# Moving the output copy of a bidirectional RWKV-7 scan from VectorE to ScalarE, with the sum over directions made in the gate stage

## The chip, the cores and the metric

The kernel runs on one core of a Trainium2 chip. The metric is the device time of one execution in microseconds (us). PE is TensorE (PEld its weight loads), DVE is VectorE, ACT ScalarE, POOL GpSimd and SP SyncE, which here issues nearly all DMAs. Each engine works through its own queue in order; semaphores tie the queues to each other.

## What is computed

The whole program is two layers over 1280 tokens (1024 and 256) of width 1024 in fp32: neighbourhood attention with its feed-forward block, then a bidirectional RWKV-7 mixer with its feed-forward block. The change touches only two stages of the RWKV-7 mixer, the scan and the gate. Of the reference, this is what they compute:

```python
def _wkv7_step(S, inp):
    r_t, w_t, k_t, v_t, aa_t, bb_t = inp
    sa = jnp.einsum('zbhij,zbhj->zbhi', S, aa_t)
    S = S * w_t[..., None, :] + sa[..., :, None] * bb_t[..., None, :] + v_t[..., :, None] * k_t[..., None, :]
    y = jnp.einsum('zbhij,zbhj->zbhi', S, r_t)
    return S, y
...
    _, ys = lax.scan(_wkv7_step, S0, seq)
    y = jnp.sum(_flip_bwd(jnp.moveaxis(ys, 0, 2)), axis=0)
    mean = jnp.mean(y, axis=-1, keepdims=True)
    var = jnp.mean(jnp.square(y - mean), axis=-1, keepdims=True)
    yn = ((y - mean) * lax.rsqrt(var + GN_EPS)).reshape(b, t, d) * ln_w.astype(f32) + ln_b.astype(f32)
    ...
    out = ((yn + bonus.reshape(b, t, d)) * g.astype(f32)).astype(h.dtype) @ w_o
```

The axis z is the direction (0 forward, 1 backward). The outputs of both directions are added, and the sum is then centred and normalised per head.

## The kernel before

The program is a row of phases with a barrier between them. The scan is `rwkv_scan` (buffers `sc_`), the gate stage `rwkv_gate` (buffers `rg_`).

**The scan.** It does not go token by token but in chunks of C = 64 tokens. Heads are taken in pairs (8 pairs, 128 partitions). A group G is four chunks of one head pair (W = 256 tokens), in both directions at once: direction 0 at column block j, direction 1 at block 4 - j, so a pair has NS = 5 groups and the scan NG = 40. Everything is software-pipelined by a fixed order: every engine runs the same loop over I = -3 ... 39 and s = 0 ... 3 (a "step"). In step s of iteration I the state chain of group I advances by one chunk; beside it the triangular inverse of group I+1 is built by products `inverse(I + 1, n)`, n = 3s, 3s+1, 3s+2, and the inputs of groups I+2 and I+3 are prepared.

One step of the chain is: `x_product` (PE), `x_copy` (ACT), `u_product` (PE, L1659), `u_copy` (ACT, L1784), `s_product` (PE, L1666), `state_out` (DVE, L1951 and L1958), and then the next `x_product`. The output y of the chunk before is made by `y_product(g - 1)` (PE, L1678 and L1680) right behind `x_product`. PE's order within a step is x, y, inverse(3s), u, then `lora` (s = 0) or `turn` (s = 2), inverse(3s+1), s, then `gram` or `turn` or `bonus`, inverse(3s+2).

Four tiles share two PSUM banks, `chain_ps[:, 0]` and `chain_ps[:, 1]`: x and s in the first, y in the second, and u in both (L1440 to L1443). So `u_product` and `y_product` wait until y of the chunk before has left PSUM:

```python
                    if 4 * G + s >= 1:
                        pe.wait_ge(d_y, 4 * G + s)
```

y is taken out by `y_out` on DVE (L1972, L1974). For the first half of a pair's chunks (j < 2, and s < 2 at j = 2) it is a copy into `yt`, the buffer of the whole pair; in the second half, where the other direction has been over these columns, it is an addition to what stands there. `y_out` comes first in DVE's step, then `level_out(3s)` and `level_out(3s+1)`, which take the inverse products out (L1940 adds, L1915 and L1917 transpose), then `state_out`. What DVE does at the end of each step stands ahead of the next step's `y_out`: at the end of s = 0 and s = 1 `gram_out` and `level_out(3s+2)`, at the end of s = 1 `sums` too (two cumulative sums, L1832 and L1833), at the end of s = 2 `bonus_rows`, `keys` and `inverse_init`, at the end of s = 3 `queries`, `bonus_out` and `inverse_init`. ACT takes the inverse's P products out by `p_copy` (L1763).

SP's queue issues in iteration I the eight loads of group I + 4, which wait for DVE and POOL to be through with group I + 2 (L1496). After the fifth group of a pair it stores `yt[:, p % 2]`, 640 KB, to the scratch tensor `ysc`; `yt` has two slots.

**The gate stage.** For each of the 8 pairs and each of three column ranges (512, 512, 256 tokens; 24 units) PE makes a centring product of y by the matrix `centre` (L2136), the sums of squares (L2145), two accumulating products for the gate (L2156, L2157), and spreads the inverse roots over the partitions (L2168). ACT squares and scales, DVE combines. SP loads `yt` and `bt`, three slots each, one pair per load.

Of the kernel before, what the change touches and what calls it, by code (L numbers as in the profile page):

```python
# [19 lines left out]
P = 128  # L20
# [1353 lines left out]
def rwkv_scan(nc, rkvl, kks, w0, w2, a0, a2, k_a, r_k, ysc, bsc, consts):  # L1374
# [7 lines left out]
    with Phase(nc, "sc") as ph:  # L1382
# [33 lines left out]
        rec = ph.sb("rec", [P, 4, Z, U, 6, C])  # L1416
        yt = ph.sb("yt", [P, 2, T])
        bt = ph.sb("bt", [P, 2, T])
# [28 lines left out]
        s_in, v_in = ph.sems("s_in", 2), ph.sems("v_in", 4)  # L1447
        y_stored, b_stored = ph.sems("y_stored", 2), ph.sems("b_stored", 2)
        pe_low, pe_bonus, pe_x, pe_u, pe_s, pe_y = (ph.sem(x) for x in ("pe_low", "pe_bonus", "pe_x", "pe_u", "pe_s", "pe_y"))
# [3 lines left out]
        a_pt, a_turn = ph.sems("a_pt", Z), ph.sems("a_turn", Z)  # L1453
        d_start, d_cum, d_run, d_tb, d_rec, d_bonus, d_two, d_sn, d_st, d_y = (
            ph.sem(x) for x in ("d_start", "d_cum", "d_run", "d_tb", "d_rec", "d_bonus", "d_two", "d_sn", "d_st", "d_y"))
        d_bm, d_gram, d_first, d_t, d_r = (ph.sems(x, Z) for x in ("d_bm", "d_gram", "d_first", "d_t", "d_r"))
# [9 lines left out]
        def group(G):  # L1466
            return 0 <= G < NG
# [11 lines left out]
        with nc.Block() as block:  # L1479
            @block.sync  # L1480
            def _(sp):
# [9 lines left out]
                def load(G):  # L1491
# [14 lines left out]
                    for z in range(Z):  # L1506
                        c = col_of(z, j)
                        sp.dma_start(vb[:, G % 4, z], rkvl[:, 2 * KT + p, c:c + W]).then_inc(v_in[G % 4], 16)

                for I in range(-4, NG):  # L1510
                    if group(I + 4):
                        load(I + 4)
                    if I >= 2 and I % NS == 2:
                        p = I // NS
                        sp.wait_ge(d_bonus, (p + 1) * NS)
                        sp.wait_ge(g_bt, (p + 1) * 2)
                        sp.wait_ge(d_two, p + 1)
                        sp.dma_start(bsc[:, p], bt[:, p % 2]).then_inc(b_stored[p % 2], 16)
                    if I > 0 and I % NS == 0:
                        p = I // NS - 1  # L1520
                        sp.wait_ge(d_y, (p + 1) * NC)
                        sp.dma_start(ysc[:, p], yt[:, p % 2]).then_inc(y_stored[p % 2], 16)
                p = PAIRS - 1
                sp.wait_ge(d_y, PAIRS * NC)
                sp.dma_start(ysc[:, p], yt[:, p % 2]).then_inc(y_stored[p % 2], 16)
                for s in range(2):
                    sp.wait_ge(y_stored[s], 16 * PAIRS // 2)
                    sp.wait_ge(b_stored[s], 16 * PAIRS // 2)

            @block.tensor  # L1530
            def _(pe):
# [118 lines left out]
                def u_product(G, s):  # L1650
                    pe.wait_ge(a_x, 4 * G + s + 1)
                    if 4 * G + s >= 1:
                        pe.wait_ge(d_y, 4 * G + s)
                    if s == 0:
                        for z in range(Z):
                            pe.wait_ge(d_t[z], 5 * G + 5)
                    for z in range(Z):
                        for h, rows in enumerate(halves):
                            last = nc.tensor.matmul(u_ps[rows, z], rf[side(h, z), G % 3, z, s], xs[side(h, z), z], start=True, stop=True)  # L1659
                    last.then_inc(pe_u, 1)  # L1660
# [8 lines left out]
                def y_product(g):  # L1669
                    if g < 0:  # L1670
                        return
                    G, s = divmod(g, U)
                    pe.wait_ge(g_st, g + 1)
                    if g >= 1:
                        pe.wait_ge(d_y, g)
                    for z in range(Z):
                        for rows in halves:
                            nc.tensor.matmul(y_ps[rows, z], st[rows, g % 2, z], rec[rows, G % 4, z, unit(z, s), 4], start=True, stop=False)  # L1678
                        for h, rows in enumerate(halves):
                            last = nc.tensor.matmul(y_ps[rows, z], tv[:, G % 2, h, s, z], nr[:, G % 3, z, h, s], start=False, stop=True)  # L1680
                    last.then_inc(pe_y, 1)
# [35 lines left out]
            def _(act):  # L1717
# [58 lines left out]
                def x_copy(g):  # L1776
                    act.wait_ge(pe_x, g + 1)
                    nc.scalar.activation(xs[:], x_ps, ACT.Copy).then_inc(a_x, 1)

                def u_copy(g):  # L1780
# [4 lines left out]
                    last.then_inc(a_u, 1)  # L1785

                for I in range(-3, NG):
                    for s in range(U):
                        if group(I):
                            x_copy(4 * I + s)  # L1790
                        p_copy(I + 1, 3 * s)
                        if group(I):
# [11 lines left out]
                        if s == 2 and group(I + 1):  # L1804
                            turn_copy(I + 1, 0)
                        p_copy(I + 1, 3 * s + 2)

            @block.vector
            def _(dve):
# [150 lines left out]

                def y_out(g):
                    if g < 0:
                        return
                    G, s = divmod(g, U)
                    p, j = divmod(G, NS)
                    dve.wait_ge(pe_y, g + 1)
                    if j == 0 and s == 0 and p >= 2:
                        dve.wait_ge(y_stored[p % 2], 16 * (p // 2))
                    c0, c1 = (col_of(z, j) + unit(z, s) * C for z in range(Z))
                    dst = strided(yt[:, p % 2], c0, [[c1 - c0, Z], [1, C]])  # L1970
                    if j < 2 or (j == 2 and s < 2):
                        nc.vector.tensor_copy(dst, y_ps).then_inc(d_y, 1)  # L1972
                    else:
                        nc.vector.tensor_tensor(dst, y_ps, dst, ALU.add).then_inc(d_y, 1)  # L1974

                for I in range(-3, NG):
                    for s in range(U):
                        g = 4 * I + s
                        if group(I):
                            y_out(g - 1)  # L1980
                        level_out(I + 1, 3 * s)
# [14 lines left out]
                        if s >= 2 and group(I + 2):  # L1996
                            inverse_init(I + 2, s - 2)
                y_out(4 * NG - 1)

# [75 lines left out]
def rwkv_gate(nc, ysc, bsc, rkvl, g2, ln_w, ln_b, consts, oh, ol):  # L2075
# [5 lines left out]
    with Phase(nc, "rg") as ph:  # L2081
# [6 lines left out]
        prm = ph.sb("prm", [P, 2, KT])  # L2088
        yt = ph.sb("yt", [P, 3, T])
        bt = ph.sb("bt", [P, 3, T])  # L2090
# [12 lines left out]
        with nc.Block() as block:  # L2103
# [24 lines left out]
            def _(pe):  # L2128
                def centre_unit(u):
                    p, g = units[u]  # L2130
                    t0, n = TOK_GROUPS[g]
                    if g == 0:
                        pe.wait_ge(y_in[p % 3], 16 * (p // 3 + 1))
                    if u >= 2:
                        pe.wait_ge(weighted, u - 1)
                    nc.tensor.matmul(cen[:, u % 2, 0:n], centre[:], yt[:, p % 3, t0:t0 + n], start=True, stop=True).then_inc(centred, 1)  # L2136

# [177 lines left out]
def trunk(nc, a, y):  # L2315
# [7 lines left out]
    rkvl = scratch("rkvl", (P, 3 * KT + 4, T))  # L2323
    ysc, bsc, kks = (scratch(x, (P, KT, T)) for x in ("ysc", "bsc", "kks"))

# [65 lines left out]
```

## Time and profile before

| | us |
|---|---|
| median of 3 runs | 5274.54 |
| lowest and highest of them | 5259.55, 5296.69 |
| the profiled execution | 5293.9 |
| its span in the trace | 5292.1 |
| stretch of the scan with 36 full groups | 2593.1 to 3910.5 |
| last y out of PSUM in the scan | 3983.1 |
| gate stage, from its first product | 3996.1 |

The sum of the prediction is made against the profiled execution and carried over to the median. A row of a table of groups gives the line, the engine, the operation, what is written and what is read, the count, the busy time with the mean of one, and the idle time of the engine in front of these instructions. A row of a timeline gives start and duration in us; what stands in square brackets is how long the engine had been idle and whom it waited for. Where a wait is for more than one semaphore, the row names what came last. A fp32 product is recorded as two or more MATMUL instructions.

### The profile page before, as it was taken

What the parts mean: (1) busy time and instruction counts of PE and PEld (TensorE: products, weight loads), DVE (VectorE), ACT (ScalarE), POOL (GpSimd) and SP (SyncE); (2) the same over time, 40 slices, a digit from 0 to 9 for tenths busy, and PEclk for the clock granted to TensorE, in tenths of its full rate; (3) what the DMA queues carried; (4) which work ended last, traced back from release to release, by engine and by line L of the source; (5) the groups of instructions that cost most, each with busy time, mean ns of one, the idle gap of its engine ahead of it and who ended that gap; (6) DMA issues with size and microseconds to landing.
All of it is one profiled execution on the core that took longest, in us unless ns stands there. A gap on an engine that the chain in (4) does not pass through costs nothing. (4 is left out here: it accounts for less than half of the span.)

```text
span 5292.1 us, 97295 instructions
## 1 busy us (share of the span) xinstructions
PE 4522.3 (85%) x41944; PEld 3688.9 (70%) x41944; DVE 2327.5 (44%) x4101; ACT 1369.9 (26%) x2742; POOL 1366.0 (26%) x954
## 2 busy tenths in 40 slices
PE   2999798999999969886666777777678899999997
PEld 1788667888888858675555565555564588888886
DVE  3011262351524331431777777777762224243341
ACT  1111273210111123441333333333331121111110
POOL 2111132211111241110544444444431121111110
PEclk6999899999999979897788778778885799999998
DMA  3212333113131222123111111111102221312214
GB/s 121 65 54 75 94 102 101 58 39 117 39 104 50 79 62 77 55 78 90 49 37 47 52 37 52 41 48 47 37 22 92 60 96 36 99 57 67 89 40 162
DMA packets 391574, 360.93 MB, mean 68 GB/s; under 512 B 61264, under 2 KB 358480, under 8 KB 390000
## 3 DMA queue, kind: packets, MB, share of 16 engines
q1 hardware_dynamic: 379312, 344.26, 21.1%
q10 hardware_dynamic: 11840, 10.49, 0.6%
q8 instruction: 333, 5.46, 0.4%
q14 instruction: 89, 0.73, 0.0%
HBM read 252.44 MB, written 102.24 MB: 67 GB/s over the span
## 5 line engine op out<-in xcount | busy, mean ns | idle before, releaser
L422 POOL TENSOR_TENSOR f_wlow<-f_raw,f_whigh 128x1024 fp32r<-128x1024 f32 (+1 forms) x152 | 360.0, 2368 | 1672.4 <-ACT f_whigh L493 1672.4
L478 PE MATMUL f_ps<-fx_hh,f_whigh 128*128 128x512 f32 (+1 forms) x2112 | 530.0, 359 | 0.0
L478 PE MATMUL f_ps<-fx_hl,f_whigh 128*128 128x512 f32 (+1 forms) x2112 | 528.9, 358 | 0.0
L478 PE MATMUL f_ps<-fx_hh,f_wlow 128*128 128x512 f32 (+1 forms) x2112 | 528.0, 358 | 0.0
L493 ACT ACTIVATE f_whigh<-f_raw 128x1024 fp32r<-128x1024 f32 (+1 forms) x152 | 156.6, 1030 | 925.1 <-PE f_ps L478 895.8
L478 PEld LDWEIGHTS f_ps<-fx_hl,f_whigh 128*128 128x128 f32 x2112 | 348.9, 189 | 66.0
L478 PEld LDWEIGHTS f_ps<-fx_hh,f_whigh 128*128 128x128 f32 x2112 | 349.0, 189 | 65.4
L478 PEld LDWEIGHTS f_ps<-fx_hh,f_wlow 128*128 128x128 f32 x2112 | 348.2, 188 | 65.9
L1599 PE MATMUL sc_inv_ps<-sc_tf,sc_bl 64*64 64x64 f32 x6400 | 316.8, 247 | 79.1 <-DVE sc_tf L1940 73.7
L478 PE MATMUL f_ps<-mo_oh,f_whigh 128*128 128x512 f32 (+1 forms) x1440 | 360.4, 359 | 26.7 <-POOL f_wlow L422 26.7
L547 DVE TENSOR_TENSOR f_xo<-f_ps,f_xo 128x512 f32<-128x512 f32 x168 | 90.7, 595 | 618.9 <-PE f_ps L478 586.8
L478 PE MATMUL f_ps<-mo_oh,f_wlow 128*128 128x512 f32 (+1 forms) x1440 | 359.9, 358 | 0.0
L478 PE MATMUL f_ps<-mo_ol,f_whigh 128*128 128x512 f32 (+1 forms) x1440 | 359.9, 358 | 0.0
L1599 PEld LDWEIGHTS sc_inv_ps<-sc_tf,sc_bl 64*64 64x64 f32 x6400 | 264.1, 155 | 125.2 <-issue 102.3
L1659 PE MATMUL sc_chain_ps<-sc_xs,sc_rf 64*64 64x64 f32 x1280 | 65.0, 276 | 284.7 <-DVE sc_yt L1972 137.6
L478 PEld LDWEIGHTS f_ps<-mo_oh,f_whigh 128*128 128x128 f32 x1440 | 240.1, 189 | 70.0 <-POOL f_wlow L422 27.3
L478 PEld LDWEIGHTS f_ps<-mo_oh,f_wlow 128*128 128x128 f32 x1440 | 239.8, 188 | 42.8
L478 PEld LDWEIGHTS f_ps<-mo_ol,f_whigh 128*128 128x128 f32 x1440 | 239.8, 188 | 42.6
L1610 PE MATMUL sc_inv_ps<-sc_pt,sc_rf 64*64 64x64 f32 x5120 | 255.1, 249 | 0.2 <-issue 0.2
L1659 PEld LDWEIGHTS sc_chain_ps<-sc_xs,sc_rf 64*64 64x64 f32 x1280 | 44.3, 159 | 302.0 <-issue 301.8
L1206 PE MATMUL ri_ps<-ri_xh,ri_whigh 128*128 128x512 f32 (+1 forms) x672 | 186.1, 387 | 74.5 <-DVE ri_xl L1322 73.5
L2047 POOL TENSOR_TENSOR sc_st<-sc_snew,sc_pc 128x128 f32<-128x128 f32 x160 | 76.6, 479 | 657.8 <-DVE sc_snew L1951 657.8
(263 smaller groups left out, 8915.4 us busy)
## 6 DMA issues: line engine op xcount, KB each, us to landing
f_xo<-xres SPq DMA_DIRECT2D x64, 640.0 KB, 4.1
xres<-f_xo SPq DMA_DIRECT2D x56, 640.0 KB, 2.9
f_raw<-in_ffn_w_gate SPq DMA_DIRECT2D x44, 512.0 KB
f_raw<-in_ffn_w_up SPq DMA_DIRECT2D x44, 512.0 KB
sc_rk<-rkvl SPq DMA_DIRECT2D x80, 256.0 KB, 3.4
rkvl<-ri_ot SPq DMA_DIRECT2D x28, 640.0 KB, 2.9
f_raw<-in_ffn_w_down SPq DMA_DIRECT2D x32, 448.0 KB
qkv_raw<-in_na_w_qkv SPq DMA_DIRECT2D x24, 512.0 KB, 5.5
```

The lines of the kernel that those rows point to most:

```text
L422: nc.gpsimd.tensor_tensor(wlow[:, m % 2, 0:kt], raw[:, 0:kt], whigh[:, m % 2, 0:kt].bitcast(F32), ALU.subtract).then_inc(cut_lo, 1)
L478: last = nc.tensor.matmul(ps[:, m % 2, n, 0:count], w[:, m % 2, k], x[:, k, t0:t0 + count], start=(k == 0 and w is whigh and x is xh), sto ...
L493: nc.scalar.activation(whigh[:, m % 2, 0:kt], raw[:, 0:kt], ACT.Copy).then_inc(cut_hi, 1)
L547: last = nc.vector.tensor_tensor(dst, src, old, ALU.add)
L1206: last = nc.tensor.matmul(ps[:, m % 2, q, 0:count], w[:, m % 2, k], src[:, k, t0:t0 + count], start=(k == 0 and w is whigh and src is xh), ...
L1599: return nc.tensor.matmul(p_ps[z][side(h, z), s * C:(s + 1) * C], bl[rows, G % 2, z, k, s], tf[rows, G % 2, z, s], start=True, stop=True)
L1610: return nc.tensor.matmul(t_ps[z][halves[h], s * C:(s + 1) * C], rf[rows, G % 3, z, s], pt[rows, z, s], start=True, stop=True)
L1659: last = nc.tensor.matmul(u_ps[rows, z], rf[side(h, z), G % 3, z, s], xs[side(h, z), z], start=True, stop=True)
L2047: nc.gpsimd.tensor_tensor(st[:, (g + 1) % 2], snew[:], scale, ALU.mult).then_inc(g_st, 1)
```

## The change

- In the scan, y leaves PSUM on ACT instead of DVE. `y_copy(4I + s - 1)` stands in ACT's step right behind `x_copy` and ahead of `p_copy(3s)`. It is always a plain copy. `u_product` and `y_product` wait for ACT's count `a_y` instead of `d_y`.
- `yt` of the scan is now one group's output in both directions, three slots of [2, 256] columns. `ysc` has a row for each direction. Each group is stored by two DMAs of 128 KB, issued by SP behind the loads of iteration I for group I - 2. 80 stores take the place of 8.
- The first copy of a group waits until the store of three groups earlier has landed.
- In the gate stage `yt` holds both directions (1280 KB per load instead of 640). The centring product of each unit becomes two products that accumulate in the same PSUM bank, one per direction.

```diff
@@ rwkv_scan @@
-        yt = ph.sb("yt", [P, 2, T])
+        yt = ph.sb("yt", [P, 3, Z, W])
-        y_stored, b_stored = ph.sems("y_stored", 2), ph.sems("b_stored", 2)
+        y_stored, b_stored = ph.sems("y_stored", 3), ph.sems("b_stored", 2)
@@ sync @@
+                def store_y(G):
+                    p, j = divmod(G, NS)
+                    sp.wait_ge(a_y, U * (G + 1))
+                    for z in range(Z):
+                        c = col_of(z, j)
+                        sp.dma_start(ysc[:, p, z, c:c + W], yt[:, G % 3, z]).then_inc(y_stored[G % 3], 16)
+
                 for I in range(-4, NG):
                     if group(I + 4):
                         load(I + 4)
...
-                    if I > 0 and I % NS == 0:
-                        p = I // NS - 1
-                        sp.wait_ge(d_y, (p + 1) * NC)
-                        sp.dma_start(ysc[:, p], yt[:, p % 2]).then_inc(y_stored[p % 2], 16)
+                    if I >= 2:
+                        store_y(I - 2)
+                store_y(NG - 2)
+                store_y(NG - 1)
@@ tensor @@
                 def u_product(G, s):
                     pe.wait_ge(a_x, 4 * G + s + 1)
                     if 4 * G + s >= 1:
-                        pe.wait_ge(d_y, 4 * G + s)
+                        pe.wait_ge(a_y, 4 * G + s)
@@ scalar @@
+                def y_copy(g):
+                    if g < 0:
+                        return
+                    G, s = divmod(g, U)
+                    act.wait_ge(pe_y, g + 1)
+                    if s == 0 and G >= 3:
+                        act.wait_ge(y_stored[G % 3], 32 * (G // 3))
+                    c0, c1 = (z * W + unit(z, s) * C for z in range(Z))
+                    nc.scalar.activation(strided(yt[:, G % 3, 0], c0, [[c1 - c0, Z], [1, C]]), y_ps, ACT.Copy).then_inc(a_y, 1)
+
                 for I in range(-3, NG):
                     for s in range(U):
                         if group(I):
                             x_copy(4 * I + s)
+                            y_copy(4 * I + s - 1)
                         p_copy(I + 1, 3 * s)
@@ vector @@
-                def y_out(g):
...
-                    dst = strided(yt[:, p % 2], c0, [[c1 - c0, Z], [1, C]])
-                    if j < 2 or (j == 2 and s < 2):
-                        nc.vector.tensor_copy(dst, y_ps).then_inc(d_y, 1)
-                    else:
-                        nc.vector.tensor_tensor(dst, y_ps, dst, ALU.add).then_inc(d_y, 1)
-
                 for I in range(-3, NG):
                     for s in range(U):
                         g = 4 * I + s
-                        if group(I):
-                            y_out(g - 1)
                         level_out(I + 1, 3 * s)
@@ rwkv_gate @@
-        yt = ph.sb("yt", [P, 3, T])
+        yt = ph.sb("yt", [P, 3, Z, T])
...
-                    nc.tensor.matmul(cen[:, u % 2, 0:n], centre[:], yt[:, p % 3, t0:t0 + n], start=True, stop=True).then_inc(centred, 1)
+                    nc.tensor.matmul(cen[:, u % 2, 0:n], centre[:], yt[:, p % 3, 0, t0:t0 + n], start=True, stop=False)
+                    nc.tensor.matmul(cen[:, u % 2, 0:n], centre[:], yt[:, p % 3, 1, t0:t0 + n], start=False, stop=True).then_inc(centred, 1)
```

## Rows read from the trace of the kernel before

**Rows 1.** The page: its first line, the span of the profiled execution.
```profile
span 5292.1 us, 97295 instructions
```

**Rows 2.** Stretches: us; busy PE, PEld, DVE, ACT, POOL; granted clock, DMA share, GB/s.
```profile
2593.10:3910.50 1317.40, 940.03 (x20593) 760.27 (x20593) 1005.59 (x2282) 493.96 (x1334) 589.52 (x534) 0.80 0.14 44
3996.00:4166.00 170.00, 165.94 (x576) 91.47 (x576) 47.29 (x109) 37.63 (x93) 22.64 (x21) 0.57 0.18 65
```

**Rows 3.** Groups of instructions, 2593.1 to 3910.5: count | busy us, mean ns | idle before.
```profile
L1833 DVE TENSOR_TENSOR_SCAN sc_run<-sc_restart,sc_sg 128x256 f32<-128x256 f32 x36 | 118.7, 3297 | 0.0
...
L1778 ACT ACTIVATE sc_xs<-sc_chain_ps 128x128 f32<-128x128 f32 x144 | 39.8, 276 | 90.0 <-PE sc_chain_ps L1646 88.7
...
L1972 DVE COPY sc_yt<-sc_chain_ps 128x128 f32<-128x128 f32 x74 | 19.0, 257 | 0.0
```

**Rows 4.** Table of waits of PE, 2593.1 to 3910.5: us, times, longest.
```profile
PE sc_chain_ps L1659 <- DVE sc_yt L1972: 130.6, 58, 4.4
PE sc_chain_ps L1659 <- DVE sc_yt L1974: 109.8, 49, 4.4
...
PE sc_chain_ps L1659 <- issue: 35.3, 33, 2.2
```

**Rows 5.** Timeline of PE, one group: start us, duration us, line, work [idle before].
```profile
3182.52 0.68 PE L1599 MATMUL sc_inv_ps<-sc_tf,sc_bl 64*64 64x64 f32 x16
3184.76 0.49 PE L1659 MATMUL sc_chain_ps<-sc_xs,sc_rf 64*64 64x64 f32 x8 [1.56 <-issue]
...
3194.68 0.34 PE L1659 MATMUL sc_chain_ps<-sc_xs,sc_rf 64*64 64x64 f32 x8 [0.41 <-DVE sc_yt L1972]
...
3206.65 0.49 PE L1659 MATMUL sc_chain_ps<-sc_xs,sc_rf 64*64 64x64 f32 x8 [3.95 <-DVE sc_yt L1972]
...
3208.40 0.37 PE L1610 MATMUL sc_inv_ps<-sc_pt,sc_rf 64*64 64x64 f32 x2
...
3216.24 0.34 PE L1659 MATMUL sc_chain_ps<-sc_xs,sc_rf 64*64 64x64 f32 x8 [1.87 <-DVE sc_yt L1974]
```

**Rows 6.** Timeline of DVE, the same group.
```profile
3179.98 0.29 DVE L1951 TENSOR_TENSOR sc_snew<-sc_chain_ps,sc_st 128x128 f32<-128x128 f32 x1 [0.36 <-PE sc_chain_ps L1666]
...
3184.41 0.25 DVE L1972 COPY sc_yt<-sc_chain_ps 128x128 f32<-128x128 f32 x1
...
3202.47 3.30 DVE L1833 TENSOR_TENSOR_SCAN sc_run<-sc_restart,sc_sg 128x256 f32<-128x256 f32 x1
...
3206.22 0.28 DVE L1972 COPY sc_yt<-sc_chain_ps 128x128 f32<-128x128 f32 x1
3206.42 0.28 DVE L1940 TENSOR_TENSOR sc_tf<-sc_inv_ps,sc_tf 128x128 f32<-128x128 f32 x1
...
3215.84 0.24 DVE L1974 TENSOR_TENSOR sc_yt<-sc_chain_ps,sc_yt 128x128 f32<-128x128 f32 x1
...
3217.74 0.29 DVE L1951 TENSOR_TENSOR sc_snew<-sc_chain_ps,sc_st 128x128 f32<-128x128 f32 x1 [0.36 <-PE sc_chain_ps L1666]
```

**Rows 7.** Timeline of ACT, step 2 of the same group.
```profile
3207.20 0.55 ACT L1784 ACTIVATE sc_tv<-sc_chain_ps 64x128 f32<-64x128 f32 x2 [4.10 <-PE sc_chain_ps L1659]
```

**Rows 8.** Timeline of POOL, step 1 to 2 of the same group.
```profile
3201.96 3.26 POOL L2039 TENSOR_TENSOR sc_bl<-sc_bm,sc_m_level 128x1280 f32<-128x1280 f32 x1
```

**Rows 9.** Waits of SP's queue, 2560 to 3990: us, times, longest.
```profile
SPq L1496 <- DVE sc_pc L1863: 1127.8, 36, 33.4
```

**Rows 10.** The stores of y of the scan: issue ns min/median/max, landing.
```profile
L1522 SPq DMA_DIRECT2D ysc<-sc_yt x7: 424/430/432, 2745.6 to 3842.8; - x7
...
DMA to landing us min/median/max: 2.9/4.9/6.3
```

**Rows 11.** Timeline of PE in the gate stage, clock at 0.50.
```profile
4061.50 1.22 PE L2157 MATMUL rg_gate<-rg_gl,rg_g2b 32*128 32x256 f32 x2
...
4069.97 2.07 PE L2157 MATMUL rg_gate<-rg_gl,rg_g2b 32*128 32x512 f32 x2
```

**Rows 12.** Timeline of PE in the gate stage, at full clock.
```profile
4160.93 1.12 PE L2157 MATMUL rg_gate<-rg_gl,rg_g2b 32*128 32x512 f32 x2
```

## Prediction: what the change does to the time

> **What bounds the kernel now.** The page gives a span of 5292.1 us [rows 1], the profiled run took 5293.9 and the runs shown have a median of 5274.5, so the sum below is made against 5294 and then set off from 5274.5. The change touches the scan and the gate stage. The table by stretches comes next [rows 2]: in 1317 us of the scan that hold 36 of its groups (the long cumulative sum at L1833 occurs 36 times [rows 3]; one more group like them runs ahead of the stretch) the granted TensorE clock is 0.80, PE is busy 940 us, DVE 1006, ACT 494. No engine is full: a group of 1317 / 36 = 36.6 us is a chain that goes from engine to engine. The gate stage is different: 166 of 170 us are PE, at a clock of 0.57.
>
> The table of waits tells what the scan's chain stops at [rows 4]. PE stands idle in front of the u product (L1659) for 130.6 + 109.8 us until DVE has moved y out of PSUM (L1972, L1974), and 35.3 us more under "issue". That is 276 us, 7.7 per group. The code says why: `u_product` waits for `d_y`, because u and y share the second bank of `chain_ps`, and on DVE `y_out` stands behind whatever the preceding step queued there.
>
> One group shows it in the timelines of PE and DVE [rows 5, 6]. Step 0: DVE reaches y at 3184.41, after `queries`, `bonus_out` and `inverse_init`; PE waits 1.56. Step 2: y has been in PSUM for long when the sum at L1833 (3.30 us) lets DVE go; y leaves at 3206.22 and u starts at 3206.65 after 3.95 idle. Step 3: behind `bonus_rows`, `keys` and `inverse_init`; u starts at 3216.24 after 1.87. Step 1 costs 0.4. Together 7.8.
>
> **y on ScalarE.** Removed from DVE: 160 `y_out`, 0.26 us each for the copying form [rows 3]. Added to ACT: 160 copies of the same 128x128 f32. The row nearest is `x_copy`, same bank pair, same shape: 276 ns [rows 3]. They add 44 us to an engine with 823 idle us in the stretch. Their place is after `x_copy` and before `p_copy(3s)`. PE issues x, y(g-1), inverse(3s), u; so y is complete before the inverse products that `p_copy` needs (0.68 us of them in step 0, the shortest case [rows 5]), and the copy of about 0.28 us lies in the shadow of these products. Without that cover, `p_copy` and all behind it on ACT (u_copy, turn_copy) would be late by up to 0.28 per step, 1.1 per group, 41 us in all. I cost it at nothing.
>
> The Trainium skill speaks against the move: "ScalarE: Activation LUTs", Rules for kernel authors, gives plain elementwise work to VectorE, up to about three times faster in bf16. The rows have fp32 and show 276 against 257 ns, so here the rule does not hold; by the rule a copy of about 0.77 us (an estimate from the page's factor) would overrun its cover by some 0.4 us a step, 60 us in all, a case that lies inside the halved one below.
>
> **Where each stall goes.** u starts as soon as PE is through with inverse(3s). What is late next is the following inverse product, which needs DVE. I walk the same group, in its own times.
> - Step 0: u moves from 3184.76 to 3183.2. Next are `lora` (slot free since `bonus_out`) and inverse(1), which needs `inverse_init`, done at 3184.41, before PE comes to it. PE sets the pace: -1.56.
> - Step 1: u moves up 0.4, but inverse(4) waits for `level_out(3)` on DVE, which only gains the place of `y_out`: -0.2.
> - Step 2: u moves to 3202.7 and `turn` follows, both within the idle time. inverse(7) then waits for `level_out(6)`, which started at 3206.42 and took 0.28, and now starts 0.20 earlier: done 3206.50. So inverse(7) starts at 3206.6 and not at 3208.40: -1.8.
> - Step 3: relative to that, PE is done with u, inverse(10) and the s product before DVE is through its `keys`. DVE is then the bound: at the old place of `y_out` (3215.84) stand the two `level_out` of 0.28 each, then `state_out` at about 3216.4, which was at 3217.74: -1.35.
>
> Sum -4.9 us on a group of 37.76 (3179.98 to 3217.74): nearly two thirds of its idle 7.8. Of the rest, some 2.1 of step 2's stall (3.95, less the 1.75 that u and `turn` took before inverse(7)) reappears in front of inverse(7), and part in front of the next x product. 37 groups give -181. The last three groups have no sums or keys ahead of y; I take -2 for them.
>
> DVE bound below: if DVE were the whole pace, a group would gain only what `y_out` occupied, 4 x 0.26 = 1.0 us, 38 in all. Above: all of the idle time, 276. I take the walk, since DVE itself has 311 idle us in the stretch [rows 2], 8.6 per group, and after the walk would still have 4.7.
>
> One collision of this kind stays where it is: the sum at L1833 lasts 3.30 us in every group while POOL runs its 3.26 us product (L2039) [rows 6, 8]. Both start a fixed number of DVE instructions after the same event, so moving y moves neither against the other: nothing.
>
> **The stores.** 8 stores of 640 KB become 80 of 128 KB, all on SP's queue, behind the loads of the same turn. SP waits 1127.8 us for DVE in the scan [rows 9], so 72 more issues (0.43 us each [rows 10], 0.8 per group) cost nothing. `y_copy` of a group's first unit waits for the store of three groups back, which SP issues more than a whole group (31.7 us after the change) earlier; a 640 KB store lands in 4.9 us [rows 10]. Hidden. The load queued behind a store is a group ahead of its need. At the scan's end two small stores replace one large: about -1.
>
> **The gate stage.** Each of 24 centring products becomes two, both waiting for nothing new. PE is the bound, so they cost their full length. The nearest row is the second accumulating product at L2157: 2.07 us for 512 columns and 1.22 for 256, at the clock of 0.50 [rows 11]; 16 x 2.07 + 8 x 1.22 = 43. At full clock 512 columns took 1.12 [rows 12]; with 0.66 for the shorter (same proportion) 23. The stage's clock of 0.57 puts 86% of its time at half: 0.86 x 43 + 0.14 x 23 = +40. The loads of y double to 1280 KB; only the first is waited for, with the parameters queued behind it. A 640 KB transfer landed in 4.9 us [rows 10], so this costs between 0 and +4.9; I take +2. The later ones are issued a pair ahead.
>
> A second rule bears here. The stage is 98% busy and yet granted 1.2 GHz for most of its time [rows 2]. The Trainium skill, "TensorE: Matmul & The Clock Gate", Part 1, has the throttled state as the default and activity as what releases it; by that rule this stage should run at 2.4 GHz, and the added products would cost 23. The row decides: 40.
>
> **Sum.** -181 - 2 + 40 + 2 - 1 = -142. 5294 becomes 5152; from the median 5274.5 it is 5132.
>
> **Rivals.**
> *The clock rises in the scan.* It was 0.80, so 40% of the time is at 1.2 GHz, and the fall in step 2 comes beside the idle 3.95. For it: the stall shrinks to 2.1 us. Against: the gate stage shows that busy does not mean fast. The Trainium skill (same page and section) would have this rival happen; the prices are the rows'. Price: a slow u product took 0.49 and a fast one 0.34 [rows 5]; with the PE-paced stretches of steps 0 and 2 (some 6 us, half of them slow today) at that ratio, 1 to 1.5 us per group, 37 to 55 in all: 5132 - 46 = 5086.
> *DVE or the hand-overs take back more.* inverse(3s+1) waits for DVE in steps I reckoned PE-paced, or every hand-over adds 0.1 to 0.2 us; the gain is halved to 2.5 us per group: -92 - 2 + 41 = -53, 5221. For it: DVE is busy 76% now and would be 85% after.
> *The stall only moves.* The u wait comes back whole at the inverse products, because `level_out` is behind the same DVE queue; the scan gains the 1.0 us of `y_out` per group or nothing, and the gate's products decide: -38 + 42 = +4, or +42 with no gain, 5279 to 5317, slower than before. It decides when a group gains under 42 / 37 = 1.1 us. Against it: the 1.75 us of u and `turn` behind the stall of step 2, which are PE's own work and are now done inside it.
> *The change does nothing for u*, because ACT reaches `y_copy` as late as DVE did. Against: ACT waited 4.10 us of step 2 for u itself [rows 7]; nothing else is queued there. Same price as the last.
>
> **Chances.** The walk (net -110 to -175): 0.55. The clock rises too (below -175): 0.18. Halved: 0.17. Stall moved or nothing gained: 0.10. About 1% (53 us) is what a measurement of this kernel tells from no change. Faster by over 1%: the first two and some two thirds of the halved, 0.84. Within 1%: 0.13. Slower: 0.03. For the range I leave out the last case and the edge of the clock's: low 5075 (the walk, clock at its upper price), high 5205 (3.0 us per group).
>
> **What would show it.** Right: the idle time in front of L1659 under 1 us per group; new idle time on PE in front of L1599 or L1610 for DVE's L1940, near 2 us per group in step 2; groups of 31.7 us; ACT copies of 0.28; the gate stage 40 us longer at about the same clock. Wrong: ACT's u_copy late, PE waiting for y on ACT, POOL colliding with DVE's two-input products (the tv product above 0.70) more often, or a gate stage whose clock has changed. The forecast falls if a group's gain differs from 4.9 by more than 2 us, or if the gate costs less than 20 or more than 60.

## The result: faster than forecast

The changed kernel takes 5031.0 us (median; 5027.3 to 5031.9) and the kernel before 5285.6 in the runs beside it (5259.6 to 5296.7): a ratio of 0.9524, 95% interval 0.9483 to 0.9564. That is 254.6 us less, where 142 were forecast, and below the end of the range (5075). The span of the profiled execution is 263.7 us shorter than that of [rows 1].

The page of the changed kernel, its first line, and its stretches (columns as in [rows 2]): the scan over 36 groups, then the gate stage from its first centring product to the first product of the feed-forward.

```profile
span 5028.4 us, 97494 instructions
```

```profile
2577.60:3683.90 1106.30, 845.19 (x20617) 693.66 (x20611) 963.67 (x2140) 522.18 (x1477) 589.99 (x535) 0.90 0.19 57
3784.80:3924.90 140.10, 123.42 (x672) 70.42 (x672) 53.23 (x120) 40.56 (x98) 28.62 (x25) 0.91 0.34 125
```

A group takes 1106.3 / 36 = 30.73 us, against 36.57 before (2577.86 to 3894.25, the same 36): 5.84 less, with the granted clock at 0.90 and not 0.80 [rows 2]. The gate stage, cut in the same way, was this before:

```profile
3996.10:4187.40 191.30, 172.25 (x624) 95.82 (x624) 53.04 (x120) 40.45 (x98) 28.43 (x25) 0.58 0.19 68
```

It holds 48 records of products more (624 to 672) and is 51.2 us shorter, at a clock of 0.91. Neither trace is an exception: in the three runs below that keep the gate stage of before the same cut gives 195.5, 196.7 and 206.2 us at clocks of 0.50 to 0.55, and in the three that keep the changed one 139.7 to 140.4 us at 0.91 and 0.92. The last 12.9 to 14.4 us of every such stretch are PE's wait for GpSimd (L422) ahead of the feed-forward.

The scan gave 211.7 us (to the last y out of PSUM), the gate stage 51.2; the feed-forward behind them is unchanged within 1.5 us. That is the whole difference.

What PE waited for besides y in the scan before, what it waits for in the changed scan (table of waits; us, times, longest), and the groups of ACT's copies of x and of y (count | busy us, mean ns | idle before):

```profile
PE sc_inv_ps L1599 <- DVE sc_tf L1940: 64.6, 72, 1.0
...
PE sc_chain_ps L1646 <- DVE sc_tv L1958: 29.7, 30, 1.2
```

```profile
PE sc_inv_ps L1604 <- DVE sc_tf L1957: 181.3, 141, 3.3
PE sc_chain_ps L1651 <- DVE sc_tv L1975: 57.9, 72, 1.2
```

```profile
L1783 ACT ACTIVATE sc_xs<-sc_chain_ps 128x128 f32<-128x128 f32 x144 | 39.9, 277 | 94.4 <-PE sc_chain_ps L1651 93.7
L1800 ACT ACTIVATE sc_yt<-sc_chain_ps 128x128 f32<-128x128 f32 x144 | 39.9, 277 | 112.8 <-PE sc_chain_ps L1685 112.8
```

The 276 us in front of u [rows 4] are gone from the table. In their place PE waits longer for DVE's `level_out` (L1957) in front of the inverse products, 5.0 us per group where it was 1.8, and 1.6 where it was 0.8 for the product with `pc` in front of x.

The prediction's walk can be laid beside the trace. These are the five `state_out` of one group before and one after, each among the shortest of its kernel, at mean clocks of 0.89 and 0.95 (start us, duration, ...). The walk itself was made on a slower group, of 37.76 us at a mean clock of 0.77:

```profile
2585.84 0.25 DVE L1951 TENSOR_TENSOR sc_snew<-sc_chain_ps,sc_st 128x128 f32<-128x128 f32 x1
2593.11 0.29 DVE L1951 TENSOR_TENSOR sc_snew<-sc_chain_ps,sc_st 128x128 f32<-128x128 f32 x1 [0.36 <-PE sc_chain_ps L1666]
2600.72 0.25 DVE L1951 TENSOR_TENSOR sc_snew<-sc_chain_ps,sc_st 128x128 f32<-128x128 f32 x1
2607.76 0.29 DVE L1951 TENSOR_TENSOR sc_snew<-sc_chain_ps,sc_st 128x128 f32<-128x128 f32 x1
...
2621.19 0.25 DVE L1951 TENSOR_TENSOR sc_snew<-sc_chain_ps,sc_st 128x128 f32<-128x128 f32 x1
```

```profile
2983.11 0.25 DVE L1968 TENSOR_TENSOR sc_snew<-sc_chain_ps,sc_st 128x128 f32<-128x128 f32 x1
2989.24 0.27 DVE L1968 TENSOR_TENSOR sc_snew<-sc_chain_ps,sc_st 128x128 f32<-128x128 f32 x1
2995.43 0.25 DVE L1968 TENSOR_TENSOR sc_snew<-sc_chain_ps,sc_st 128x128 f32<-128x128 f32 x1
3002.30 0.29 DVE L1968 TENSOR_TENSOR sc_snew<-sc_chain_ps,sc_st 128x128 f32<-128x128 f32 x1
...
3013.55 0.25 DVE L1968 TENSOR_TENSOR sc_snew<-sc_chain_ps,sc_st 128x128 f32<-128x128 f32 x1
```

| to the `state_out` of | before | after | difference | forecast |
|---|---|---|---|---|
| step 3 | 7.27 | 6.13 | -1.14 | -1.35 |
| step 0 | 7.61 | 6.19 | -1.42 | -1.56 |
| step 1 | 7.04 | 6.87 | -0.17 | -0.2 |
| step 2 | 13.43 | 11.25 | -2.18 | -1.8 |
| group | 35.35 | 30.44 | -4.91 | -4.9 |

Between these two groups the whole gain is the walk's. Step by step it is off by up to 0.4 us, and that the errors cancel to 0.01 is luck. Step 2 was not at the same clock in both. These are its stretches, before, after, and after in a group where the clock was low:

```profile
2607.76:2621.19 13.43, 6.87 (x170) 5.65 (x170) 11.03 (x20) 3.22 (x9) 7.54 (x6) 0.75 0.01 2
```

```profile
3002.30:3013.55 11.25, 5.71 (x168) 4.65 (x166) 10.85 (x20) 3.38 (x10) 7.55 (x6) 0.94 0.01 4
2971.57:2983.11 11.54, 7.33 (x168) 6.07 (x166) 10.85 (x19) 3.38 (x10) 7.55 (x6) 0.64 0.01 1
```

At a low clock on both sides step 2 gained 1.9 us, and 1.8 were forecast. The mean group gained 0.9 us more than these two, because the slow groups went. Two groups of before and the longest kind of group after, as stretches:

```profile
2577.86:2613.20 35.34, 23.83 (x572) 19.37 (x572) 27.58 (x64) 13.68 (x38) 17.19 (x17) 0.90 0.14 39
3088.83:3127.94 39.11, 29.71 (x569) 24.06 (x572) 28.20 (x66) 13.59 (x37) 15.78 (x15) 0.67 0.16 52
```

```profile
2700.46:2731.76 31.30, 24.68 (x595) 20.13 (x589) 27.18 (x63) 14.81 (x42) 15.81 (x15) 0.87 0.18 53
```

Before, groups run from 35.3 us at a clock of 0.90 to 39.1 at 0.67, 1.2 above the shortest in the mean. After, they run from 30.5 to 31.3, 0.2 above the shortest. (In both kernels every fifth group is 0.5 to 0.7 us longer in its step 0 at a clock of 1.00; that is not the clock.) By this cut 36 x 4.9 = 176 us of the scan are the walk, and 36 x 0.94 = 34 went with the slow groups. The cut is a reckoning and not a proof: in the scan before, step 2 was never at a high clock (13.42 to 13.51 us at 0.63 to 0.75), so a part of the 176 can be the clock as well.

### The profile page after: what moved, and what is told of

It is laid out like the page before. It is cut to its first block and busy times, and to the rows that moved or that the text cites. A ratio compares the mean times of both kernels' runs of the same rounds, so it can differ in the third digit from the quotient of the medians.

```text
span 5028.4 us, 97494 instructions
## 1 busy us (share of the span) xinstructions
PE 4377.3 (87%) x41992; PEld 3594.9 (71%) x41992; DVE 2281.3 (45%) x3941; ACT 1402.2 (28%) x2902; POOL 1367.3 (27%) x954
## 5 line engine op out<-in xcount | busy, mean ns | idle before, releaser
L422 POOL TENSOR_TENSOR f_wlow<-f_raw,f_whigh 128x1024 fp32r<-128x1024 f32 (+1 forms) x152 | 360.0, 2369 | 1671.5 <-ACT f_whigh L493 1671.5
L1604 PE MATMUL sc_inv_ps<-sc_tf,sc_bl 64*64 64x64 f32 x6400 | 313.7, 245 | 215.5 <-DVE sc_tf L1957 196.2
L1604 PEld LDWEIGHTS sc_inv_ps<-sc_tf,sc_bl 64*64 64x64 f32 x6400 | 259.9, 152 | 265.4 <-issue 223.7
L2038 POOL TENSOR_TENSOR sc_bl<-sc_bm,sc_m_level 128x1280 f32<-128x1280 f32 x80 | 246.9, 3086 | 0.0
L1768 ACT ACTIVATE sc_pt<-sc_inv_ps 128x256 f32<-128x256 f32 x320 | 122.1, 382 | 406.5 <-PE sc_inv_ps L1604 406.5
L568 DVE TENSOR_TENSOR f_gp<-f_ps,f_rs 128x1024 f32<-128x1024 f32 x44 | 53.9, 1226 | 356.4 <-PE f_ps L478 327.0
```

The source lines that it names most:

```text
L422: nc.gpsimd.tensor_tensor(wlow[:, m % 2, 0:kt], raw[:, 0:kt], whigh[:, m % 2, 0:kt].bitcast(F32), ALU.subtract).then_inc(cut_lo, 1)
L568: nc.vector.tensor_tensor(gp[:, 1:1025], flat(s), rs[:, 0:1024], ALU.mult)
L1604: return nc.tensor.matmul(p_ps[z][side(h, z), s * C:(s + 1) * C], bl[rows, G % 2, z, k, s], tf[rows, G % 2, z, s], start=True, stop=True)
L1768: nc.scalar.activation(dst, src, ACT.Copy).then_inc(a_pt[z], 1)
L2038: nc.gpsimd.tensor_tensor(bl[:, G % 2, z], src, mask, ALU.mult).then_inc(g_bl[z], 1)
```

## The experiments

Two theories stood after the result. A: TensorE's clock rose in both stages, and the extra products themselves raised it in the gate stage. B: something else in the new layout made the gate stage shorter (the loads, the [P, 3, Z, T] tiles, the earlier start), and in the scan DVE's relief is worth more than the walk says.

Each ratio below is to the kernel before in the runs beside it; their median was 5295.0 us for the four experiments on the gate stage, 5296.7 for the split product and the products in three places, and 5304.1 for the others.

**The kernel before with the centring product made twice.**

```diff
-nc.tensor.matmul(cen[...], centre[:], yt[...], start=True, stop=True)
+nc.tensor.matmul(cen[...], centre[:], yt[...], start=True, stop=False)
+nc.tensor.matmul(cen[...], centre[:], yt[...], start=False, stop=True)
-        "centre": np.eye(P) - ...
+        "centre": 0.5 * (np.eye(P) - ...)
```

> The kernel before, with only the gate stage's PE work of the change: every centring product is made twice into the same PSUM bank with half the matrix (the result is the same; loads and scan are those of before). Theory A, the added dense products themselves lift the TensorE clock of the stage: its clock goes from 0.58 to about 0.9, the stage from 191 us (first centring product to the first product of the feed-forward block) to about 140, the whole from 5286 to about 5235. Rival B, the clock was raised by something else (the doubled loads, or the state in which the stage begins): clock stays near 0.57, the products cost their 40 us, the whole goes to about 5325.

Measured: 5250.4 us, ratio 0.9915 (0.9893 to 0.9937). The stage:

```profile
3997.90:4136.20 138.30, 121.10 (x672) 69.66 (x672) 53.08 (x120) 40.45 (x98) 28.61 (x25) 0.94 0.27 94
```

The 24 added products alone take the stage from 191.3 to 138.3 us. The scan, untouched, has groups of 36.68 us. B's new layout is not needed for it.

**The changed kernel without the second centring product** (`L2136` taken out, `stop=True` on the first). This kernel leaves the backward direction out of the output.

> The changed kernel without the second centring product: the gate stage reads direction 0 alone, the backward direction is left out of the output. Loads, stores and the scan are those of the changed kernel. Theory A (the added products lift the clock): the stage falls back to the low clock, 0.58, and takes about 190 us instead of 140, so the whole goes from 5031 UP to about 5080 although work is taken away. Rival B: the stage keeps its clock of 0.91 and gets shorter by the product's 23 us, 5008. The scan shows no difference under either: groups of 30.7 us.

Measured: 5067.8 us, ratio 0.9589 (0.9533 to 0.9645). That is 37 us above the changed kernel's median, but the two ratios were taken on different occasions and their intervals overlap; the stage shows it more surely.

```profile
3787.60:3948.50 160.90, 135.32 (x625) 76.56 (x625) 52.18 (x120) 40.57 (x98) 28.61 (x25) 0.73 0.29 109
```

Less work, a lower clock, 20.8 us more; 190 us at 0.58 had been expected. That the clock is 0.73 here and 0.50 to 0.58 in the kernels with before's layout, with the same products, shows that something besides the added products also bears on it; what, is open.

**Which products lift the clock?** The kernel before with one wasted copy of a dense product, or one wasted copy of each product of two columns:

```diff
+nc.tensor.matmul(gate[...], g2a[...], gl[:, 0, t0:t0 + n], start=True, stop=True)
 nc.tensor.matmul(gate[...], g2a[...], gl[:, 0, t0:t0 + n], start=True, stop=False)
```

```diff
+nc.tensor.matmul(sums[..., 2 * b:2 * b + 2], sq[...], block64[:, 0:P:HD], start=True, stop=True)
 last = nc.tensor.matmul(sums[..., 2 * b:2 * b + 2], sq[...], block64[:, 0:P:HD], ...)
```

> The kernel before with 24 wasted products in the gate stage: the first product of the gate (L2156, 128 rows by 512 or 256 columns) is made twice, the first result is overwritten. Theory A says that any dense product of this kind will do: stage about 140 us, whole 5235. If only the centring product's place matters (it is what the next unit begins with), the clock stays at 0.58 and the whole is 5325.

> The kernel before with other wasted products in the gate stage: the sums of squares (L2145, 128 rows by 2 columns, four per unit) are made twice. PE is busy for about the same added time as in the run with dense products (some 30 us at the low clock), but with hardly any columns. Theory A in its form 'dense products lift the clock': the clock stays at 0.58 or falls, the stage grows by 30 us, 5316. Theory A in its form 'more busy time lifts the clock': stage about 140 us, 5235.

Measured: 5267.7 us, ratio 0.9949 (0.9926 to 0.9971) for the dense one, 5313.3 us, ratio 1.0049 (1.0023 to 1.0075) for the narrow ones. The two stages, dense first:

```profile
3996.90:4159.50 162.60, 133.86 (x673) 75.28 (x673) 51.59 (x120) 40.46 (x98) 28.49 (x25) 0.88 0.23 80
```

```profile
4004.60:4216.95 212.35, 197.46 (x785) 122.09 (x785) 53.84 (x120) 40.45 (x98) 28.41 (x25) 0.57 0.18 61
```

Wasted dense work shortened the stage by 29 us; wasted narrow work, with which PE was busy for 93% of it (before: 172.25 of 191.3 us, 90%), lengthened it by 21 (by 6 to 17 against the three other traces of that stage, where PE was busy for 90 to 92%) and left the clock where it was; the whole became 18 us longer. So A holds for added dense products, and a larger share of busy time alone did not raise the clock. The two runs differ in the place and the number of the products as well as in their shape, so which of these decided is not shown. The dense one fell short of the 140 us that were expected. A part of that is a wait of PE for DVE in front of the doubled product, which was 3.8 us in the stage before:

```profile
PE rg_gate L2156 <- DVE rg_t L2250: 13.6, 21, 1.9
```

**The kernel before with y still on DVE, but read earlier in its queue** (`y_out` stands right behind the last `level_out` of the step, ahead of the sums, `keys`, `bonus_out` and `inverse_init` that it used to stand behind; in step 3 it stands behind `queries`).

```diff
-                        if group(I):
-                            y_out(g - 1)
                         level_out(I + 1, 3 * s)
...
                         level_out(I + 1, 3 * s + 2)
+                        if group(I) and s < 3:
+                            y_out(g)
...
                             queries(I + 3)
+                        if s == 3 and group(I) and I < NG - 1:
+                            y_out(g)
```

> The kernel before with y still taken out by VectorE, but at another place of its queue: y_out of a chunk stands behind level_out(3s+2) of the step before (behind queries in step 3), ahead of the sums, keys, bonus_out and inverse_init that it used to wait for. Gate stage and stores are those of before. Theory, it is the place in the queue that counted: the 276 us of waits in front of the u product all but vanish, the scan gains what the change gained (212 us) less the 1.0 us per group that y_out itself takes on DVE, so about 175, the whole goes from 5295 to about 5120. Rival, it is the relief of VectorE: then the queue is as full as before and the whole stays above 5250.

Measured: 5175.0 us, ratio 0.9768 (0.9718 to 0.9817), groups of 33.33 us at a clock of 0.82. The waits:

```profile
PE sc_inv_ps L1599 <- DVE sc_tf L1940: 171.2, 107, 3.3
...
PE sc_chain_ps L1659 <- DVE sc_yt L1972: 8.7, 22, 0.4
PE sc_chain_ps L1659 <- DVE sc_yt L1974: 7.7, 14, 0.6
```

```profile
DVE sc_yt L1974 <- PE sc_chain_ps L1680: 27.1, 28, 1.4
DVE sc_yt L1972 <- PE sc_chain_ps L1680: 13.4, 18, 1.4
```

The place alone, with no engine relieved, takes the stall in front of u away (16.4 us are left of 276) and is worth 3.2 of the 5.8 us per group. The total is a miss: 5120 had been expected. The other 2.6 us, cut in the same way as above, are 1.24 between the shortest groups (31.73 against 30.49), where DVE has 1.1 us of copies per group (144 of 0.27 to 0.28 us) and waits 1.1 for y, and 1.36 in the slower ones: the mean group is 1.60 above the shortest here and 0.24 in the changed kernel, at a clock of 0.82 against 0.90. So both halves of the change count: when y is read, and by whom. How much of the second half is the clock is not shown by itself.

**The changed kernel with a wasted DVE instruction** in the old place of `y_out`, and **with a second copy on ACT** behind `y_copy`.

```diff
+nc.vector.transpose(spare[:, 0:Z * C], ident[:])
```

```diff
+nc.scalar.activation(spare[:], ident[:], ACT.Copy)
```

> The changed kernel with one wasted VectorE instruction (a 128x128 block transpose SBUF to SBUF, about 0.28 us, no wait) at the place where y_out stood, 160 in all. The prediction's walk has VectorE as the bound in steps 1, 2 and 3 at that place and PE in step 0: +0.2 to 0.28 in three of four steps, 0.6 to 0.85 us per group, 22 to 31 us in all. Rival, VectorE is nowhere the bound (the relief was worth nothing): 0. Rival, it is the whole pace: 4 x 0.28 x 37 = 41 or more.

> The changed kernel with a second, wasted ScalarE copy of 128x128 f32 (about 0.28 us, SBUF to SBUF) behind each y copy, 160 in all. The prediction costed the copy at nothing, because it lies in the shadow of the inverse products; for the second one the shadow has to be 0.56 deep: 0 where it is (0.7 to 1.3 us of products), so within 5 us of the changed kernel. Rival, ScalarE's place in the chain has no slack: +0.28 per step, 1.1 per group, +41.

Measured: DVE 5087.7 us, ratio 0.9613 (0.9574 to 0.9652), groups of 32.38 us; ACT 5031.9, ratio 0.9505 (0.9467 to 0.9543), groups of 30.71. The copy on ACT costs nothing, and another one did not either. Four times 0.31 us on DVE cost 1.65 us per group in the mean, more than their own 1.24. But the groups are of two kinds, a shorter one and, 15 of 36 times, a longer one:

```profile
2993.34:3024.40 31.06, 22.81 (x576) 18.68 (x576) 27.57 (x65) 14.49 (x42) 15.80 (x14) 0.94 0.18 54
3024.40:3058.22 33.82, 26.56 (x576) 21.50 (x576) 28.23 (x67) 14.54 (x42) 15.78 (x14) 0.80 0.17 49
```

The first stands against 30.44 in the table above: 0.6 us more, nothing in steps 3 and 0 (6.06 and 6.20 us), 0.19 in step 1 and 0.49 in step 2. That is what the walk gives (0.6 to 0.85), with PE setting the pace of step 0. The longer kind has its extra 2.8 us in steps 3 and 0, at step clocks of 0.50 and 0.76. So DVE sets the pace of steps 1 and 2, and most of the rest of the cost goes with the clock. That rest is why this kernel is slower than the changed one by some 47 us (0.9613 against 0.9524 of 5290), where 22 to 31 had been expected.

**The kernel before with wasted products in its idle places.** 128x128 products of 64 columns stand in front of u: first 12 in step 2 alone, then 3, 9 and 4 in steps 0, 2 and 3.

```diff
                     pe.wait_ge(a_x, 4 * G + s + 1)
+                    if s != 1 and group(G + 3):
+                        for _ in range((3, 0, 9, 4)[s]):
+                            nc.tensor.matmul(chain_ps[:, 0, 128:128 + C], ident[:], block64[:, 0:C], start=True, stop=True)
```

> The kernel before, with 12 wasted products (128 rows, 128x64, into the part of the bank that the u product overwrites) in PE's idle time in front of the u product of step 2, about 2.5 us of the 4 to 4.4 us of idle time. Everything else is as before, y is still late. Theory, the extra microsecond per group that the change gained beyond the walk is the TensorE clock: the clock of the scan rises from 0.80 towards 0.90, turn, inverse(7) and the next products run at 2.4 GHz, groups go from 36.6 to about 35.5, the whole from 5295 to about 5255. Rival, the extra gain is not the clock: groups stay at 36.6 (or grow, if the products do not fit into the idle time).

> The kernel before, with wasted 128x128 products of 64 columns put in front of the u product in three of the four steps (3, 9 and 4 of them in steps 0, 2 and 3; up to 0.45 us each at the low clock), so that all three places where PE stands idle for the copy of y are filled with work and nothing else is moved. Theory (the idle places in front of u are what the granted clock of the scan falls behind, and those falls make the mean group of before 36.6 us against 35.3 us in its groups of clock 0.90): the scan's clock rises from 0.80 to about 0.9 and the mean group falls to 35.3 to 35.8 us, 30 to 45 us in all, a total of 5250 to 5275. Rival (the clock does not come from these idle places): clock 0.80 to 0.82, a group of 36.3 to 36.9, no change in the total. Where the filler overruns its gap the group gets longer by the overrun at either clock.

Measured: 5302.6 us, ratio 1.0002 (0.9983 to 1.0022), clock 0.81, groups of 36.61 for the first; 5283.5 us, ratio 0.9964 (0.9939 to 0.9988) for the second, whose scan is

```profile
2574.48:3876.95 1302.47, 1089.44 (x21744) 905.71 (x21742) 1007.92 (x2283) 494.65 (x1332) 590.12 (x535) 0.84 0.14 45
```

With products in all three places the clock rises to 0.84 and a group takes 1302.5 / 36 = 36.18 us: 0.4 of the 1.2 us that the slow groups cost. The first run changed nothing in the mean. Both are misses: a clock near 0.90 and 5255, then 5250 to 5275 us, had been expected. Neither filled the places exactly. PE still waits 142 us in front of u in the first run and 109 in the second, of 276, and at the low clock the 12 products overran their place: they took 2.9 us at the high clock and 5.4 at the low one. Two of the first run's steps 2 show what its mean hides:

```profile
3003.27:3015.44 12.17, 9.68 (x208) 8.46 (x206) 11.05 (x21) 3.35 (x9) 7.55 (x6) 0.93 0.01 3
2857.14:2871.86 14.72, 13.54 (x204) 12.19 (x201) 11.06 (x20) 3.33 (x9) 7.56 (x6) 0.62 0.01 3
```

With y read where it always was, step 2 takes 12.17 us where the clock stayed high, against 13.43 before, and 14.72 where it did not. So a high clock was worth 1.3 us in that step. The idle time is part of what holds the scan's clock down; for how much of it is not settled by these runs, since the gain and the overrun are mixed in their means. The changed kernel is less busy (845 of 1106 us) than the second of them and has the higher clock. What gave it the rest is open.

**What the changed kernel waits for next.** DVE's running sum (L1850) takes 3.3 us beside GpSimd's product for the level blocks. Both timelines in the changed kernel:

```profile
2976.51 3.27 POOL L2038 TENSOR_TENSOR sc_bl<-sc_bm,sc_m_level 128x1280 f32<-128x1280 f32 x1
```

```profile
2977.02 3.32 DVE L1850 TENSOR_TENSOR_SCAN sc_run<-sc_restart,sc_sg 128x256 f32<-128x256 f32 x1
```

The run with y read earlier on DVE had already shown what the sum costs alone, because there GpSimd's product had slid onto the sum ahead of it:

```profile
L1832 DVE TENSOR_TENSOR_SCAN sc_cum<-sc_restart,sc_sg 128x256 f32<-128x256 f32 x37 | 126.2, 3410 | 0.0
L1833 DVE TENSOR_TENSOR_SCAN sc_run<-sc_restart,sc_sg 128x256 f32<-128x256 f32 x37 | 24.4, 659 | 0.0
```

The edit: of the second direction's product only the first level's block stays, the other four are made a step later.

```diff
-                    nc.gpsimd.tensor_tensor(bl[:, G % 2, z], src, mask, ALU.mult)
+                    level_blocks(G, z, 0, INV if z == 0 else 1)
...
+                        if s == 3 and group(I + 2):
+                            if group(I + 3):
+                                pool.wait_ge(d_rec, I + 4)
+                            level_blocks(I + 2, 1, 1, INV)
```

> The changed kernel, with GpSimd's product of the four masked level blocks of the second direction split in two: the part for the first level stays in its place, the part for the other four is issued later, in the last step of the group, where DVE has no instruction with two SBUF inputs running. Nothing of the computation is left out. In the changed kernel the running sum on DVE takes 3.3 us in each group while that GpSimd product (3.27 us) is in flight, against 0.66 us for the same sum where no such product runs. Theory (the two engines lock each other out at the SBUF, and after the change DVE paces the group): the sum falls to 0.7 to 1.0 us, a group from 30.7 to 28.0 to 28.8 us, 70 to 100 us in all, so 4930 to 4960 us. Rival (the blocks come late for the inverse products in PE, or the later piece only locks out another DVE instruction): the group stays within 0.5 us of 30.7 and the time within 20 us of 5031.

Measured: 4948.1 us (4945.4 to 4953.1), ratio 0.9337 (0.929 to 0.9384), the fastest of all. The scan, and the same pair of instructions:

```profile
2575.42:3608.11 1032.69, 826.09 (x20614) 673.87 (x20609) 917.07 (x2140) 516.13 (x1477) 596.70 (x571) 0.94 0.20 61
```

```profile
2974.16 1.11 POOL L2042 TENSOR_TENSOR sc_bl<-sc_bm,sc_m_level 128x256 f32<-128x256 f32 x1
```

```profile
2974.67 1.15 DVE L1852 TENSOR_TENSOR_SCAN sc_run<-sc_restart,sc_sg 128x256 f32<-128x256 f32 x1
```

In both kernels the sum ends 0.55 us after GpSimd's product does (2979.78 and 2980.34; 2975.27 and 2975.82). So its length is the rest of that product and its own work. A group takes 28.69 us in the mean, 2.04 less, where the sum is 2.2 shorter. That the two are near each other is partly chance: the commonest group takes 27.7 us at a clock of 1.00, 2.7 less than the shortest of the changed kernel, and the mean is held up by slower groups, the longest of 33.66 us at 0.70. How much of the gain is the clock was not tested.

## Why the prediction was wrong, point by point

- *The stall in front of u and where it goes.* Right in mechanism: each step gained what was forecast within 0.4 us, and u's wait is gone. The -4.91 against -4.9 is luck to this degree: the errors of the steps cancel, step 2 had a low clock on one side and a high one on the other, and the slow group that the walk was made on has no like in the changed scan. The new idle time is in front of L1604, as foretold, 3.2 us per group more than before in all; the walk had put a number, near 2, only on that of step 2.
- *The copy on ACT costs nothing.* Right: 277 ns against 276 in the row, and doubled it still cost nothing. The price of the slower copy in the prediction, 0.4 us a step, does not follow from its own numbers: 0.77 less a cover of 0.68 is 0.09 in the shortest case.
- *PE sets the pace of step 0.* Right: -1.42 against -1.56, and with an instruction added to DVE that step still takes 6.20 us where the clock is high. DVE kept 142.6 / 36 = 4.0 idle us per group, against 4.7 forecast.
- *The stores.* Right. They land in 3.2 us in the median and nothing waits for them.

```profile
ysc<-sc_yt SPq DMA_DIRECT2D x80, 128.0 KB, 3.2
```

- *The first load +2, the last store -1.* From the scan's end to the first centring product it is 13.4 us and was 13.0: together +0.4, not +1.
- *The clock of the scan stays.* Wrong, and the smaller miss. The mean clock went to 0.90. The cut by groups puts 34 us to it, with the open end named there; the rival had 37 to 55, and a chance of 0.18. (From the rival's own rows, 3 us of slow time at 0.34 / 0.49, the price is 0.9 us per group and not 1 to 1.5.) Its argument against itself, that the gate stage shows that busy does not mean fast, is the sentence that misled: that stage is busy with other products.
- *The gate stage +40.* Wrong in sign, and the larger miss: it was -51 with the 24 products in it. The step that failed is "The row decides: 40". The price of a product was taken at the clock of the stage before, as if the stage owned that clock. In the trace the 24 second products are these (two shapes), 22.3 us, which is the full-clock price of 23 that the prediction had and put aside:

```profile
L2136 PE MATMUL rg_cen<-rg_yt,rg_centre 128*128 128x512 f32 x32 | 17.5, 629 | 0.0
...
L2136 PE MATMUL rg_cen<-rg_yt,rg_centre 128*128 128x256 f32 x16 | 4.8, 379 | 0.0
```

And the other products of the stage got shorter with them: PE's busy time in all fell from 172.3 to 123.4 us. A range that held this would have needed a case in which the added work lifts the clock of what stands around it. The Trainium skill, "TensorE: Matmul & The Clock Gate", Part 1, has activity as what releases the throttle. The trace agrees for the added dense products (0.58 to 0.94), and not for the narrow ones (0.57, though PE was busy for the largest share of that stage).
- *The sum.* In the span, scan -211.7 against -184, gate stage and its start -51 against +42: 28 + 93 = 121 of the 122 us between the forecast's 142 and the 263.7 measured.

## What to carry to other kernels

When a bank of PSUM is shared, look at who reads it and what is queued ahead of that read: moving the copy to an engine that is idle there was worth 5.8 us in a mean group of 36.6, and moving it ahead of the long instructions in the queue of the same engine 3.2, before any work was saved. A step by step walk from one profiled group gave each step within 0.4 us, but it says nothing of slow groups, so first sort the groups by clock, and compare the shortest as well as the mean: an added DVE instruction cost 0.6 us in the one and 1.65 in the other. And where a stage's granted clock is far from 1, price every product that is added or removed at both levels of the clock, together with all work around it: here 22 us of added dense products made a stage 51 us shorter.

## What the runs showed of the hardware

- A stage of fp32 products, PE busy for 98% of it [rows 2], stayed near 1.2 GHz (clock 0.57; 0.50 to 0.58 in the four traces of this stage). One dense product more in each unit, useful or wasted, brought it to 0.88 to 0.94; 80 more products of two columns did not (0.57).
- In the scan the granted clock did not follow PE's busy share: 0.81 with wasted products in step 2's idle place, 0.84 with some in three (PE busy 1089 of 1302 us), 0.90 in the changed kernel (845 of 1106), 0.94 with the split product (826 of 1033).
- A DVE sum with two inputs in SBUF waited for a GpSimd product that started first, and ended 0.55 us after it, whether the product took 3.27 or 1.11 us. The Trainium skill, "SBUF — State Buffer", section "SBUF: two separate sides", states such a lock, held for a whole instruction; the trace agrees (3.3 us beside the product, 0.66 without it).
